# The transposed activations of a hybrid decoder layer: TensorE transposes replaced by crossbar DMA transposes

### Which function is being tuned?

```python
h = rms_norm(x, norm_gain[l])                 # (B, 4096, 1024)
z = jnp.einsum("bsd,de->bse", h, w_in[l])     # 1024 -> 6144, all inputs of both head groups
...
xc = causal_depthwise_conv(x_lru, conv_w[l], conv_b[l])
y_lru = rg_lru(xc, ...) * silu(g_lru)         # group A, width 1024
att = diff_attention(q, k, zv, rel_bias, lam) # group B, 8 heads
y_att = rms_norm(att, subln_gain[l]) * (1.0 - lam_init) * silu(g_att)
x = x + jnp.einsum("bse,ed->bsd", concatenate([y_lru, y_att]), w_out[l])
```

### Which lines change?

The gain is now applied by VectorE together with the reciprocal root, by one operation with two inputs whose output is a bf16 tile `xn` of its own (two buffers). The gain lies in SBUF as one row repeated on 128 partitions, loaded at the start. One DMA transpose for each group of 512 tokens, issued from SyncE's queue, writes `xT` straight from `xn`; the next load of the `xa` buffer is issued behind it. `xT` is laid out by blocks of 128 tokens, so a projection over 512 tokens reads four runs of 128. The TensorE transposes and the copies from PSUM are gone. GpSimd, ScalarE and VectorE wait for all eight transposes at the stage's end, and TensorE for those of the tokens that it reads.

```diff
-    xT = sb("xT", [128, 8, S], BF16)
+    xT = sb("xT", [128, 32, 8, 128], BF16)
...
+    gbc = sb("gbc", [128, D], F32)
+    xn = [sb("xn%d" % i, [128, 4, D], BF16) for i in range(2)]
...
-        for tg in range(8):
-            buf = xa[tg % 2]
-            pe.wait_ge(s_xn, 4 * (tg + 1))
-            for c in range(8):
-                if tg:
-                    pe.wait_ge(s_xev, 8 * (tg - 1) + c + 1)
-                for j in range(4):
-                    t = pe.transpose(ps[:, c, j * 128:(j + 1) * 128], buf[:, j, c * 128:(c + 1) * 128], ident)
-                t.then_inc(s_xtr, 1)
...
-                m = pe.matmul(ps[:, bank, :], w[:, k, :], xT[:, k, tc * 512:(tc + 1) * 512], start=(k == 0), stop=(k == 7))
+                m = pe.matmul(ps[:, bank, :], w[:, k, :], xT[:, 4 * tc:4 * tc + 4, k, :], start=(k == 0), stop=(k == 7))
...
+        v.wait_ge(d_gbc, 16)
         for tg in range(8):
-            buf = xa[tg % 2]
             v.wait_ge(s_rstd, tg + 1)
+            if tg >= 2:
+                v.wait_ge(d_xT[tg - 2], 16)
             for j in range(4):
-                v.tensor_scalar(out=buf[:, j, :], in0=buf[:, j, :], scalar1=col(small, SM_RSTD + tg * 4 + j), scalar2=1.0,
-                                op0=ALU.mult, op1=ALU.mult).then_inc(s_xn, 1)
-            for c in range(8):
-                v.wait_ge(s_xtr, 8 * tg + c + 1)
-                v.tensor_scalar(out=xT[:, c, tg * 512:(tg + 1) * 512], in0=ps[:, c, :], scalar1=col(cvec, CV_NG + c), scalar2=None,
-                                op0=ALU.mult).then_inc(s_xev, 1)
-        v.wait_ge(s_xev, 64)
+                v.scalar_tensor_tensor(out=xn[tg % 2][:, j, :], in0=xa[tg % 2][:, j, :], scalar=col(small, SM_RSTD + tg * 4 + j), in1=gbc[:],
+                                       op0=ALU.mult, op1=ALU.mult).then_inc(s_xn, 1)
+        for tc in range(8):
+            v.wait_ge(d_xT[tc], 16)
...
-        g.wait_ge(s_xev, 64)
+        g.wait_ge(s_xn, 32)
+        for tc in range(8):
+            g.wait_ge(d_xT[tc], 16)
...
+        sp.dma_start(out=gbc[:], in_=bass.AP(ngr_d.tensor, 0, [[0, 128], [1, D]])).then_inc(d_gbc, 16)
...
-        for tg in range(2, 8):
-            sp.wait_ge(s_xtr, 8 * (tg - 1))
-            sp.dma_start(out=xa[tg % 2][:], in_=x_d[tg * 512:(tg + 1) * 512, :].rearrange("(j p) d -> p j d", p=128)).then_inc(d_xa[tg % 2], 16)
+        for tg in range(8):
+            sp.wait_ge(s_xn, 4 * tg + 4)
+            sp.dma_start_transpose(out=xT[:, 4 * tg:4 * tg + 4].rearrange("p a k n -> p (a k) n"),
+                                   in_=xn[tg % 2][:].rearrange("p j d -> p (j d)")).then_inc(d_xT[tg], 16)
+            if tg < 6:
+                sp.dma_start(out=xa[tg % 2][:], in_=x_d[(tg + 2) * 512:(tg + 3) * 512, :].rearrange("(j p) d -> p j d", p=128)
+                             ).then_inc(d_xa[tg % 2], 16)
```

More of the change, by code:

```diff
@@ L90, in build @@
     win_d = dram("w_in", [D, DIN], F32, "ExternalInput")
+    ngr_d = dram("ngr", [1, D], F32, "ExternalInput")
     wout_d = dram("w_out", [2048, D], F32, "ExternalInput")
@@ L177, in build @@
     s_rb, s_bmm, s_bcp, s_lprod, s_lexp, s_lruc = (sem(n) for n in ("s_rb", "s_bmm", "s_bcp", "s_lprod", "s_lexp", "s_lruc"))
-    s_rstd, s_xn, s_xtr, s_xev = (sem(n) for n in ("s_rstd", "s_xn", "s_xtr", "s_xev"))
+    s_rstd, s_xn = (sem(n) for n in ("s_rstd", "s_xn"))
+    d_gbc = sem("d_gbc")
+    d_xT = [sem("d_xT%d" % i) for i in range(8)]
     s_dgw, s_pxl, s_pgl, s_pcv, s_pr, s_pi = (sem(n) for n in ("s_dgw", "s_pxl", "s_pgl", "s_pcv", "s_pr", "s_pi"))
@@ L233, in tensor_engine @@
         pe.wait_ge(s_bcp, 9)
-        for tg in range(8):
-            buf = xa[tg % 2]
-            pe.wait_ge(s_xn, 4 * (tg + 1))
-            for c in range(8):
-                if tg:
-                    pe.wait_ge(s_xev, 8 * (tg - 1) + c + 1)
-                for j in range(4):
-                    t = pe.transpose(ps[:, c, j * 128:(j + 1) * 128], buf[:, j, c * 128:(c + 1) * 128], ident)
-                t.then_inc(s_xtr, 1)
-        pe.wait_ge(s_xev, 64)
         def proj(w, bank, tc):
             for k in range(8):
-                m = pe.matmul(ps[:, bank, :], w[:, k, :], xT[:, k, tc * 512:(tc + 1) * 512], start=(k == 0), stop=(k == 7))
+                m = pe.matmul(ps[:, bank, :], w[:, k, :], xT[:, 4 * tc:4 * tc + 4, k, :], start=(k == 0), stop=(k == 7))
             return m
@@ L257, in tensor_engine @@
             use = u * UB
+            if c == 0:
+                for q in range(2):
+                    pe.wait_ge(d_xT[s_ * 2 + q], 16)
             for q in range(2):
@@ L297, in tensor_engine @@
                     for k in range(8):
-                        m = pe.matmul(ps[:, tb % 4, :], xT[:, k, tb * 128:(tb + 1) * 128], wv[:, k, :], start=(k == 0), stop=(k == 7))
+                        m = pe.matmul(ps[:, tb % 4, :], xT[:, tb, k, :], wv[:, k, :], start=(k == 0), stop=(k == 7))
                     m.then_inc(s_pv_v, 1)
@@ L404, in scalar_engine @@
                            scale=-0.5).then_inc(s_rstd, 1)
-        act.wait_ge(s_xev, 64)
+        for tc in range(8):
+            act.wait_ge(d_xT[tc], 16)
         act.wait_ge(s_lruc, 3)
@@ L842, in _prep_shared @@
         "cvec": cvec,
+        "ngr": f(inp["norm_gain"]).reshape(1, 1024),
         "lamv": lamv,
```

### Where does the old version spend its time?

The page is one execution under the profiler, slowest core; times in us unless marked ns, Lnnn a source line. Parts: engine busy times, 40 slices in busy tenths (PEclk is TensorE's granted clock), DMA queues, the critical chain, the costliest instruction groups (busy, mean ns, idle before and its releaser), DMA issues.

```text
span 2773.0 us, 47870 instructions; the slowest of 8 cores (2747.1 to 2773.0 us)
## 1 busy us (share of the span) xinstructions
PE 2182.6 (79%) x15890; PEld 1169.9 (42%) x15890; DVE 1271.3 (46%) x3175; ACT 1723.5 (62%) x2244; POOL 40.1 (1%) x50
## 2 busy tenths in 40 slices
PE   3477777729887889778878897887887888883999
PEld 2333333314454455345445444544544543551444
DVE  4567788753443453453354335435434434430111
ACT  3278788740687679579668346876966876880000
POOL 0000000000000000000000000000000000000000
PEclk9799999979899899889989998998998998996999
DMA  4511121030100100100020001001000000006665
GB/s 145 141 20 27 27 35 27 20 53 1 12 11 5 14 9 7 13 10 7 3 34 7 5 1 18 7 5 16 9 5 3 9 7 1 11 6 149 232 209 201
DMA packets 91639, 105.67 MB, mean 38 GB/s; under 512 B 44771, under 2 KB 72716, under 8 KB 91404
## 3 DMA queue, kind: packets, MB, share of 16 engines
q1 hardware_dynamic: 40748, 68.53, 7.7%
q0 software_dynamic: 46048, 17.30, 5.7%
q10 hardware_dynamic: 4608, 16.78, 1.5%
HBM read 86.34 MB, written 33.57 MB: 43 GB/s over the span
## 4 chain that ended last, share of the span: by engine, by line
PE 55%; DVE 17%; issue 10%; ACT 9%; DMA 7%; DVEq 1%; POOL 0%; ACTq 0%; SPq 0%; POOLq 0%
PE ps L348 16%; PE ps L247 13%; PE ps L327 11%; ACT pt L478 7%; PE ps L367 6%; PE ps L298 4%; DVE ps L640 3%; DVE accs L675 3%; DMA mixc<-mixscr 2%; PE ps L270 2%; PE ps L379 2%; DVE xc L571 2%; DMA wo<-w_out 1%; DVE uu L585 1%; DVE gl L593 1%
## 5 line engine op out<-in xcount | busy, mean ns | idle before, releaser
L478 ACT ACTIVATE pt<-ps 128x1024 bf16<-128x1024 f32 (+3 forms) x1152 | 1025.9, 964 | 231.3 <-DVE ps L640 133.6
L348 PE MATMUL ps<-Vc,pt 128*128 128x129 bf16 x8448 | 716.5, 229 | 77.0 <-DVE accs L675 73.7
L348 PEld LDWEIGHTS ps<-Vc,pt 128*128 128x128 bf16 x8448 | 514.0, 101 | 327.7 <-issue 316.3
L327 PE MATMUL ps<-qT,kT 64*128 64x512 bf16 (+3 forms) x1152 | 437.2, 381 | 141.7 <-ACT pt L478 140.1
L328 PE MATMUL ps<-qT,kT 64*128 64x512 bf16 (+3 forms) x1152 | 445.4, 388 | 0.0
L247 PE MATMUL ps<-xT,wh 128*128 128x512 bf16 x1536 | 366.3, 390 | 9.2 <-DVE yat L712 7.1
L640 DVE TENSOR_TENSOR ps<-ps,biasT 128x256 f32<-128x256 f32 (+1 forms) x624 | 203.9, 376 | 263.4 <-PE ps L328 260.9
L367 PE MATMUL ps<-wo,mixc 128*128 128x512 bf16 x1024 | 224.3, 381 | 47.4 <-DMA wo<-w_out 43.7
L247 PE MATMUL ps<-xT,wl 128*128 128x512 bf16 x1024 | 228.9, 382 | 13.8 <-DMA wl<-w_in 13.8
L247 PEld LDWEIGHTS ps<-xT,wh 128*128 128x128 bf16 x1536 | 153.1, 100 | 200.9 <-issue 31.1
L327 PEld LDWEIGHTS ps<-qT,kT 64*128 64x128 bf16 x1152 | 106.9, 93 | 290.9 <-issue 210.8
(11 more groups left out here) (91 smaller groups left out, 1920.8 us busy)
## 6 DMA issues: line engine op xcount, KB each, us to landing
xa<-x SPq DMA_DIRECT2D x8, 2048.0 KB, 9.7
mixc<-mixscr SPq DMA_DIRECT2D x8, 2048.0 KB, 12.8
xres<-x SPq DMA_DIRECT2D x32, 512.0 KB, 5.5
out<-ores ACTq DMA_DIRECT2D x32, 512.0 KB, 5.4
mixscr<-ylb SPq DMA_DIRECT2D x32, 256.0 KB, 2.3
mixscr<-yat SPq DMA_DIRECT2D x64, 128.0 KB, 1.8
wh<-w_in POOLq DMA_DIRECT2D x24, 256.0 KB, 7.8
wl<-w_in POOLq DMA_DIRECT2D x16, 256.0 KB, 5.4
```

The costliest lines, as they stand in the source:

```text
L327: pe.matmul(ps[:, b, c0:512], kT[0:64, kb * 128:(kb + 1) * 128], qT[0:64, qc * 512 + c0:(qc + 1) * 512], start=True, stop=True)
L348: m = pe.matmul(ps[:, 4 + a // 3, o0:o0 + 129], p_[:, comp, j * 128:(j + 1) * 128], Vc[:, kb, h % 4, 0:129], start=(kb == 0 and a % 3 == 0 ...
L478: act.activation(out=pt[i % NPT][:, :, c0:512], in_=ps[:, b:b + 2, c0:512], func=AF.Exp).then_inc(s_exp, 1)
```

### How long did it take before?

| what | value |
|---|---|
| time, median of three runs | 2771.78 us (2768.1 to 2775.13) |
| profiled execution, span of its slowest core (core 7) | 2773.0 us |
| spans of the other cores | 2747.1 to 2767.1 us |
| TensorE matmuls, busy share of the span | 79% |
| ScalarE, VectorE, GpSimd, busy share | 62%, 46%, 1% |
| last copy to `xT` begins (core 7) | 123.34 us |
| transposes in the first stage, TensorE (256 of 128x128 float32) | 41.5 us busy, 339 ns each |
| copies to `xT`, VectorE (64 of 128x512) | 44.8 us busy, 747 ns each |
| sums of squares, ScalarE (32 of 128x1024) | 33.8 us busy, 1056 ns each |
| projections of the recurrent group and of the heads, TensorE | 228.9 and 366.3 us busy |

### Did it help?

Run time went up by 0.64%.

The changed kernel takes 2791.74 us (median of six runs, 2784.81 to 2802.12) against 2771.26 us for the kernel before (six runs, 2768.1 to 2775.13). The ratio is 1.0064, with a 95% interval of 1.0043 to 1.0084: slower by about 18 us by the ratio (the two medians lie 20.5 us apart). Some executions are some per cent longer, with the cores of a die at a lower granted clock (one of the first experiment took 2930.43 us, at 0.82 on one die and 0.90 on the other); the ratios and intervals leave them out, while the medians given for the experiments contain them, so there the ratio is the number to read.

The account below looks back on a forecast made before the run. The prediction took the ring of each x buffer to bound the first stage: 46 us for the first pair, 90 for three rounds, 10 for the last transpose, 146 us, 22 later than 124. Forecast 2793 us, range 2768 to 2845.

Parts of the forecast that it names:

- the TensorE transposes cost 5.5 us of a round: First stage: the change takes TensorE's transposes, 5.5 us, out of each 23.05 us round of an x buffer.
- the longer two-input operation takes 2.1 us of it back: First-stage normalisation on VectorE: about 1219 ns instead of 687 per operation, 4.9 us for four, putting 2.1 us back.
- The DMA transpose, taken at 8 us: First stage, each 1 MB transpose: 4.5 us at the loads' rate, 14 us at 55 ns a packet; 8 us taken.
- the load follows it in the queue: First stage: the next x load comes behind the DMA transpose in the same queue, adding the transpose to the round.
- the sum of 20 us and the transpose: First-stage round when the load follows the transpose: about 20 us plus the transpose's time.
- The other bound: First-stage round if the DMA engines are full: the time of two loads and two transposes.
- The forecast round of about 30 us: First stage: with the transpose at 8 us, a round of about 30 us, three rounds after the first pair of groups.
- the term of the first stage: End of the first stage: 146 us instead of 124 us, 22 us later.
- everything behind the first stage keeps its length: All stages after the first: the change acts only in the first stage, so their length should not change.
- the projections keep their rate: Projections behind the first stage: reading runs of 128 contiguous elements, they were expected to run as fast as before.
- the idle first stage of TensorE costs nothing: First stage: leaving TensorE without work there should cost nothing.
- The rival: First stage: 4.5 us transposes beside loads, round 24.5 us, 2774 us in all; chances 0.12 faster, 0.30 within 0.3%.

Follow-up runs that it names:

- the first experiment: The changed kernel with two issues swapped in SyncE's queue, the next x load ahead of the group's DMA transpose: 2777.73 us, 1.0008 times the kernel before.

### Why was the prediction right in its total and not in its parts?

Forecast were 2793 us, and 2791.74 us were measured. That the two meet is in part luck, since two errors of size worked against each other: the first stage lost 9.8 us on average over the cores where 22 us were forecast, and the end of the kernel lost 6.0 us where nothing was forecast. These 15.8 us are the means over the cores of one profiled execution of each kernel; the one of the changed kernel, 2786.81 us, is 5 us below the median of its six runs, and no trace shows where the rest of the 20.5 us between the medians lies.

The main cause of the loss is as forecast in kind, and it stands for about 10 of those 16 us. A first-stage buffer of x is loaded again only when the queue that loads it has issued the DMA transpose of its group. In the traces of the cores each such issue holds the queue for 4.8 to 6.0 us, and the second one of the first round for 9.4 to 12.1 us. With nothing changed but the order of these two issues, the load ahead of the transpose, the kernel took 1.0008 times the time before (0.9995 to 1.002) instead of 1.0064, and the first projection started at 133.2 us instead of 145.0 us. How much of that is the hold of the queue itself, and how much the order in which the DMA engines get the bytes, was not separated.

- That the TensorE transposes cost 5.5 us of a round and the longer two-input operation takes 2.1 us of it back held. Four of the new operations take 4.88 us, 2.13 us more than the 2.75 us before. Without any transposes the round was 19.7 us on average over the cores (20.8 us on the slowest), against the 20 us forecast.
- The DMA transpose, taken at 8 us out of 4.5 to 14 us, was too long. It moves as 4096 packets of data, as assumed, but each took 22 ns on average on its DMA engine and not 55 ns, and it lands in 6.7 us alone. That the load follows it in the queue held: the load is issued when the transpose's issue ends, after about 5 us, and its first packet started between 0.2 us before and 1.7 us after the transpose's last one. With that, the sum of 20 us and the transpose held too, for 19.7 us without transposes and 24.7 us with them leave 5 us for the transpose. The other bound, two loads and two transposes through full engines, fits the run with the load ahead, where two stretches on core 2 had DMA shares of 1.08 and 1.04 and the round was 21.4 us on average over the cores. The forecast round of about 30 us was also more than its own terms give for a load that waits (20 + 8 = 28 us). The round was 24.7 us on average, 1.6 us longer than the 23.2 us before, and not 7 us longer. Of the 9.8 us, 0.9 us lie ahead of the first normalisation, 3.6 us in the first round, 3.6 us in the next two and 1.6 us behind them. On the core that starts its projections last, the last transpose was done at 140.2 us and not at 146 us. So the term of the first stage, 22 us, was too large by a factor of two.
- That everything behind the first stage keeps its length failed. The stretch from the last head projection to the end grew by 6.0 us on average: 2.5 us ahead of the output projection, 3.9 us in it, and 0.4 us given back in the tail. The 2.5 us are no more than that stretch gains with the gain's load alone (2.8 us); the 3.9 us are set apart from it. In the output projection TensorE waits for loads of the mixed rows that land in 12.5 to 13.3 us (medians of the cores) where the medians before were 10.7 to 12.8 us. With TensorE's idle first stage filled with transposes of a constant the output projection still took 228.8 us, and without any DMA transposes 226.9 us; the new layout alone and the gain's load alone left it at 223.5 and 223.6 us, as before the change. Which part of the change brings it is not settled.
- That the projections keep their rate held. The new layout alone ran at 1.0001 times the time before, and a projection's matmul has a median of 379 ns in both traces.
- That the idle first stage of TensorE costs nothing held for the projections that follow. The granted clock was 0.50 while TensorE ran nothing (core 0 of the changed kernel, 63.98 to 112.00 us). But before the change TensorE also waited 11 to 14 us for weights ahead of its first projection, and on core 7 the granted clock was 0.50 in the last part of that wait, from 126.81 to 136.49 us. The first 32 matmuls of the projections took 8.4 to 9.9 us over the cores in the changed kernel and 8.0 to 9.9 us before.
- The rival, transposes at the loads' rate that pass beside the loads, did not come in the kernel as written. A transpose's packet of 256 bytes took 18 ns (median), a load's packet of 4096 bytes 159 ns, which is about 1.8 times as long for a byte. Nor did a transpose pass beside the load behind it, whose first packet started 0.2 us before the transpose's last one at the earliest.

### What carries over to other kernels?

A DMA transpose was not a cheap entry in a queue here: its issue held the issuing engine for 4.8 to 12.1 us, so put the loads that feed the next round ahead of it, or the time saved on the compute engines can be lost in the queue. When work moves from TensorE to the DMA engines, look first at their share in that stretch: here it went from 0.48 to 0.96, and even in the better order the round came to 21.4 us, only 1.8 us below the 23.2 us before. An unchanged later stage has to be read too, on every core, before a total that fits a forecast is taken as its proof.

### What did the runs show of the hardware?

The issue of one DMA transpose of 128x4096 bf16 kept SyncE's queue busy for 4.8 to 5.0 us when nothing was ahead of it, 4.8 to 6.0 us in the later rounds of the changed kernel (up to 6.2 us with TensorE's idle time filled), 9.4 to 12.1 us when a transpose and a 2 MB load had just gone out, and 9.4 to 11.7 us when a 2 MB load had gone right ahead; a plain 2 MB load took 0.4 to 0.6 us to issue in the changed kernel and with the load ahead. How this comes about was not tried.

One such transpose is 4096 packets of 256 bytes. A packet took 18 ns (median; 22 ns on average) of its DMA engine, a plain load's packet of 4096 bytes 159 ns (about 200 ns on average).

While GpSimd filled 64 KB a partition at the start, for 27.4 us, a small VectorE copy took 20.69 us, where it took 0.56 us in the changed kernel. VectorE's operations that began at 6.84, 6.91 and 7.86 us all ended at 28.5 us, when the fill ended at 28.46 us.
